# Eight cores of a hybrid attention layer: the state values, rows and first projection weights of the sample stage are requested during the latent stage, which also does the state softmax

## The diff under test

The tiles for the state values, the samples' own rows, biases, head masks and softmax are laid out for both stages. SyncE requests the small tiles behind the last window, the projection weights of columns 0 and 1 once head 7's queries are made, and the values once 48 of the 64 units have been weighed (the values lie over the `v` tile of heads 0, 1, 4 and 5). The state softmax moves to ticks 57 to 60 of the latent stage and its two zero fills to tick 49. The sample stage keeps `values()` and what follows it, without two waits on transfers there and without one spare matmul. The output stage loads columns 2 to 7.

```diff
@@ -1244,8 +1247,8 @@
         wk, wv = keep["wk"], keep["wv"]
         q = [m.sb(f"q_{h}", [P, 2, OWN], F32R) for h in ("hi", "lo")]
         k = [[m.sb(f"k{b}_{h}", [P, SEQ], F32R) for h in ("hi", "lo")] for b in range(2)]
-        v_hi = m.sb("v_hi", [P, 2, BLOCKS_K, 3, HD], F32R)
-        v_lo = m.sb("v_lo", [P, 2, BLOCKS_K, 3, HD], F32R)
+        v_hi = [keep["v0"][0], m.sb("v1_hi", [P, BLOCKS_K, 3, HD], F32R)]
+        v_lo = [keep["v0"][1], m.sb("v1_lo", [P, BLOCKS_K, 3, HD], F32R)]
...
+        s = {n: m.sem(n) for n in (
+            "st_turned", "negated", "a_exped", "scaled", "p_turned", "zeroed")}
+        small_in = keep["small_in"]
...
+        STATE = (H - 1) * NU + 1
...
+                for tk in range(DT):
+                    src = t["hs"][tk, :].rearrange("(w g h d) -> h w g d", w=3, g=NG, h=H)
+                    sp.dma_start(row_[tk * H:(tk + 1) * H, :, :, :], src).then_inc(small_in, 16)
+                sp.dma_start(bias[:, :, :], t["sample_alibi"]).then_inc(small_in, 16)
+                for q4 in range(DT):
+                    sp.dma_start(keep["sample_heads"][q4 * R:(q4 + 1) * R, :], t["sample_heads"])\
+                        .then_inc(small_in, 16)
+
+                sp.wait_ge(j_ready, J_AT["q", H - 1] + 1)
+                for c in range(2):
+                    load_projections(sp, t, keep, c)
+
+                sp.wait_ge(pv_ready, (H - 2) * NU)
+                for tk in range(DT):
+                    for g in range(NG):
+                        for lo, hi, src in window_rows(t, tk, g, 1):
+                            sp.dma_start(keep["sample_v"][tk][lo:hi, g, :], src).then_inc(keep["sample_v_in"], 16)
+
             @block.gpsimd
             def _(pool):
                 pool.memset(ones[:, :], 1.0).then_inc(ones_set, 1)
...
@@ -1517,6 +1543,9 @@
                         products(WINDOW_AT[tick])
                     if tick == GATHER_TICK:
                         gather_pages()
+                    if tick == STATE - 8:
+                        pool.memset(own2[:, :], 0.0).then_inc(s["zeroed"], 1)
+                        pool.memset(pz[:, :, :, :], 0.0).then_inc(s["zeroed"], 1)
 
                 each_tick(body)
                 for arrived in keep["pages_in"]:
...
@@ -1612,6 +1641,17 @@
                         exps(tick)
                     if tick == 0:
                         rotated_keys(1)
+                    if tick == STATE + 1:
+                        act.wait_ge(s["negated"], 1)
+                        act.activation(sr[:, :], sr[:, :], ACT.Exp, bias=stat[:, 1:2], accum_out=stat[:, 2:3])\
+                            .then_inc(s["a_exped"], 1)
+                    if tick == STATE + 3:
+                        act.wait_ge(s["p_turned"], 1)
+                        act.wait_ge(s["zeroed"], 2)
+                        for tk in range(DT):
+                            r = slice(tk * H, (tk + 1) * H)
+                            act.activation(pz[:, :, tk, r],
+                                           A[1][:, 0:NG * R].rearrange("p (g r) -> p g r", g=NG)[:, :, r], ACT.Copy)
                     for task in SIDE[tick]:
                         if task[0] == "weigh":
                             act.wait_ge(exp_in, task[1] + 1)
...
@@ -1780,6 +1820,36 @@
                     dve.wait_ge(a_ready, n + 1)
                     dve.tensor_tensor(uT[:, 0:4, cols], A[n % 2][:, :].rearrange("p (c n) -> p c n", c=4),
                                       gates[:, 0:4, cols], ALU.mult).then_inc(a_out, 1)
+
+                def own_scores():
+
+                    dve.wait_ge(small_in, 16 * (2 * DT + 1))
+                    dve.wait_ge(dotted, len(WINDOWS))
+                    then(dve.tensor_tensor(own3, row_[:, 0, :, :], row_[:, 1, :, :], ALU.mult))
+                    then(dve.tensor_reduce(stat[:, 0:NG], own3, AX.X, ALU.add))
+                    then(dve.tensor_scalar(sr[:, NG * P:NG * P + NG], stat[:, 0:NG], A_SCALE, None, ALU.mult))
+
+                def state_maxima():
+                    dve.wait_ge(s["st_turned"], 1)
+                    then(dve.scalar_tensor_tensor(sr[:, 0:NG * P], A[0][0:R, 0:NG * P], A_SCALE,
+                                                  bias[:, :, :].rearrange("p g k -> p (g k)"), ALU.mult, ALU.add))
+                    then(dve.tensor_reduce(stat[:, 0:1], sr[:, :], AX.X, ALU.max))
+                    dve.tensor_scalar(stat[:, 1:2], stat[:, 0:1], -1.0, None, ALU.mult).then_inc(s["negated"], 1)
+
+                def state_shares():
+                    dve.wait_ge(s["a_exped"], 1)
+                    then(dve.reciprocal(stat[:, 3:4], stat[:, 2:3]))
+                    dve.tensor_scalar(sr[:, :], sr[:, :], stat[:, 3:4], None, ALU.mult).then_inc(s["scaled"], 1)
+
+                def own_shares():
+                    dve.wait_ge(s["scaled"], 1)
+                    for g in range(NG):
+                        last = dve.tensor_scalar(own3[:, g, :], row_[:, 2, g, :], sr[:, NG * P + g:NG * P + g + 1], None,
+                                                 ALU.mult)
+                    then(last)
+                    dve.wait_ge(s["zeroed"], 1)
+                    then(dve.tensor_tensor(own2[0:R, :], own3[:, 0, :], own3[:, 1, :], ALU.add))
+                    then(dve.tensor_tensor(own2[0:R, :], own2[0:R, :], own3[:, 2, :], ALU.add))
 
                 def body(tick):
                     if tick < 0:
...
@@ -1807,6 +1877,13 @@
                         scores_of_window(WINDOW_AT[tick - 2])
                     if tick == TABLE_TICK:
                         places()
+                    if tick == STATE:
+                        own_scores()
+                        state_maxima()
+                    if tick == STATE + 2:
+                        state_shares()
+                    if tick == STATE + 3:
+                        own_shares()
 
                 each_tick(body)
 
...
@@ -1998,6 +2075,17 @@
                             row(task)
                         elif task[0] == "turn":
                             turn(task)
+                    if tick == STATE:
+                        pe.wait_ge(dotted, len(WINDOWS))
+                        pe.wait_ge(a_out, len(A_AT))
+                        for g in range(NG):
+                            last = pe.transpose(A[0][0:R, g * P:(g + 1) * P], st[:, g, :], ident[:, :])
+                        last.then_inc(s["st_turned"], 1)
+                    if tick == STATE + 2:
+                        pe.wait_ge(s["scaled"], 1)
+                        for g in range(NG):
+                            last = pe.transpose(A[1][:, g * R:(g + 1) * R], sr[:, g * P:(g + 1) * P], ident[0:R, 0:R])
+                        last.then_inc(s["p_turned"], 1)
 
                 each_tick(body)
 
...
@@ -2049,87 +2128,24 @@
         OL = m.ps("OL", [P, 512])
         A = m.ps("A", [P, 512])
         W = m.ps("W", [P, 512])
-        tS, tP, tO, pO = A[:, 0:NG * P], A[:, NG * P:NG * P + NG * R], A[:, NG * P + NG * R:512], V[:, :]
-
-        v_in = [m.sem(f"v_in{u}") for u in range(DT)]
+        tO, pO = A[:, 0:R], V[:, :]
+
+        v_in = keep["sample_v_in"]
         s = {n: m.sem(n) for n in (
-            "bias_in", "row_in", "heads_in", "st_turned", "biased", "own_scored", "own_put",
-            "maxed", "negated", "a_exped", "inverted", "scaled", "p_turned", "pT_out", "own_mult", "own_added",
-            "own_turned", "o_chosen", "pv_ready", "o_added", "selfm", "a_gated", "b_gated", "ones_set",
-            "zeroed", "n_ready", "new_out", "topped", "top_turned", "rmaxed", "rmax_wide", "mb_turned", "mb_out",
-            "centred", "exped", "p_summed", "folded_set", "ol_ready", "ol_inverted", "ol_scaled", "ol_turned", "olT_out",
-            "ob_ready")}
-
-        def load_values(eng, tokens):
-            for tk in tokens:
-                for g in range(NG):
-                    for lo, hi, src in window_rows(t, tk, g, 1):
-                        eng.dma_start(v[tk][lo:hi, g, :], src).then_inc(v_in[tk], 16)
+            "o_chosen", "pv_ready", "o_added", "a_gated", "b_gated", "ones_set", "own_turned", "n_ready", "new_out",
+            "topped", "top_turned", "rmaxed", "rmax_wide", "mb_turned", "mb_out", "centred", "exped", "p_summed",
+            "folded_set", "ol_ready", "ol_inverted", "ol_scaled", "ol_turned", "olT_out", "ob_ready")}
 
...
@@ -2175,16 +2190,12 @@
                     .then_inc(s["centred"], 1)
                 dve.tensor_tensor(sx[0:DT, NPG, :], sx[0:DT, NPG, :], mb[0:DT, :], ALU.subtract)\
                     .then_inc(s["centred"], 1)
-                own_scores()
-                maxima()
-                shares()
                 dve.wait_ge(s["exped"], 1)
...
@@ -2194,21 +2205,11 @@
 
             @block.scalar
             def _(act):
-                load_values(act, (0,))
                 act.wait_ge(s["top_turned"], 1)
                 act.wait_ge(s["mb_turned"], 1)
                 act.activation(mb[:, :], N[:, P * 2:P * 2 + R], ACT.Copy).then_inc(s["mb_out"], 1)
```

(78 more changed lines are left out.)

## What the kernel has to compute

```python
def _dilated_sample(q, k_all, v_all, n_buf, window, dil, slopes):
    ...
    s = jnp.einsum('bthd,btjhd->bhtj', q, kg).astype(jnp.float32) * A_SCALE + bias[:, None, :]
    s = jnp.where(valid, s, -jnp.inf)
    lse = jax.nn.logsumexp(s, axis=-1)
    p = jnp.exp(s - lse[..., None]).astype(vg.dtype)
    o = jnp.einsum('bhtj,btjhd->bthd', p, vg)
    return o, jnp.moveaxis(lse, 1, 2)

def _combine_groups(outs, lses):
    o = jnp.stack(outs)
    w = jax.nn.softmax(jnp.stack(lses), axis=0).astype(o.dtype)
    y = jnp.einsum('gbsh,gbshd->bshd', w, o)
    return y.reshape(y.shape[0], y.shape[1], A_WIDTH)

def _mla_sample(q_nope, q_pe, c_kv, k_pe, ckv_past, kpe_past, w_uk, w_uv):
    ...
    p = jax.nn.softmax(s, axis=-1).astype(c_kv.dtype)
    o_lat = (jnp.einsum('bhtk,bkc->bthc', p[..., :P], ckv_past)
             + jnp.einsum('bhtk,bkc->bthc', p[..., P:], c_kv))
    o = jnp.einsum('bthc,chd->bthd', o_lat, w_uv)
    return o.reshape(Bd, T, H * B_VDIM)

def _merge(x, oa, za, ob, zb, ma, mb, w_proj_a, w_proj_b, w_out, g_post):
    pa = (oa * jax.nn.silu(za)) @ w_proj_a
    pb = (ob * jax.nn.silu(zb)) @ w_proj_b
    m = jax.nn.sigmoid(ma) * pa + jax.nn.sigmoid(mb) * pb
    return x + rms_norm(m @ w_out, g_post)
```

## Where the time went without the edit

| what | value |
|---|---|
| time, three runs | 776.5 us median (772.57, 776.5, 777.11) |
| the profiled execution's own time | 780.7 us |
| its span on the slowest core (7) | 778.9 us |
| spans of the eight cores | 759.4 to 778.9 us |
| PE busy | 713.8 us, 92% of the span |
| DVE, ACT, POOL busy | 409.3, 345.6, 189.5 us |
| granted TensorE clock, mean of core 7 | 0.957 |
| sample stage on core 7, first to last instruction | 681.9 to 705.8 us |

### Its profile

One profiled execution on the slowest core, in us unless ns is written; L12 is line 12 of the kernel. 1 busy time (PEld: TensorE's weight loads), 2 busy tenths in 40 slices (PEclk: granted clock), 3 DMA queues, 4 the chain that ended last, 5 costly groups with the idle time before them and its releaser, 6 DMA issues. The chain is left out here.

```text
span 778.9 us, 13048 instructions; the slowest of 8 cores (759.4 to 778.9 us)
## 1 busy us (share of the span) xinstructions
PE 713.8 (92%) x4808; PEld 633.9 (81%) x4808; DVE 409.3 (53%) x935; ACT 345.6 (44%) x766; POOL 189.5 (24%) x208
## 2 busy tenths in 40 slices
PE   6799999989999999999999978999999699868996
PEld 3689999889999998989999945788888589835882
DVE  3477576332233323555445456688888451455634
ACT  4477675443423223444434345565465343313422
POOL 0111111110000101111111244656555332131440
PEclk9999999999999999999999999999999875977999
DMA  6656644468627272497444233021112400066711
GB/s 172 173 172 171 181 121 125 106 168 186 169 82 161 68 188 71 126 182 194 119 116 100 66 105 114 1 54 30 56 54 54 164 28 1 1 196 222 215 51 55
DMA packets 70516, 89.93 MB, mean 115 GB/s; under 512 B 9975, under 2 KB 55919, under 8 KB 70148
## 3 DMA queue, kind: packets, MB, share of 16 engines
q1 hardware_dynamic: 62326, 54.23, 26.6%
q0 software_dynamic: 6608, 32.38, 15.8%
q10 hardware_dynamic: 1520, 2.49, 1.1%
HBM read 83.79 MB, written 16.30 MB: 129 GB/s over the span
## 5 line engine op out<-in xcount | busy, mean ns | idle before, releaser
L107 PE MATMUL dil_J<-early_xT_hi,early_xd_hi 128*128 128x260 f32 (+5 forms) x480 | 160.2, 334 | 1.9 <-PEq L233 1.9
L108 PE MATMUL dil_J<-early_xT_lo,early_xd_hi 128*128 128x260 f32 (+5 forms) x480 | 149.3, 311 | 0.0
L109 PE MATMUL dil_J<-early_xT_hi,early_xd_lo 128*128 128x260 f32 (+5 forms) x480 | 149.3, 311 | 0.0
L107 PEld LDWEIGHTS dil_J<-early_xT_hi,early_xd_hi 128*128 128x128 f32 x480 | 90.4, 188 | 5.7 <-issue 2.0
L108 PEld LDWEIGHTS dil_J<-early_xT_lo,early_xd_hi 128*128 128x128 f32 x480 | 90.5, 188 | 3.5
L109 PEld LDWEIGHTS dil_J<-early_xT_hi,early_xd_lo 128*128 128x128 f32 x480 | 90.3, 188 | 1.9
L1488 POOL TENSOR_TENSOR mla_p_lo<-mla_p,mla_p_hi 128x512 fp32r<-128x512 f32 (+1 forms) x64 | 71.4, 1126 | 75.6 <-ACT mla_p_hi L1591 73.5
L793 POOL DMA_DIRECT2D scr_oa<-dil_rec x22 | 14.0, 642 | 181.8 <-DVE dil_rec L1046 181.8
L107 PE MATMUL front_gp<-early_xT_hi,front_w 128*128 128x260 f32 x192 | 55.9, 291 | 2.2 <-ACT all_gates L390 2.2
L131 POOL DMA_DIRECT2D all_raw<-in_w_in x26 | 23.1, 890 | 138.0 <-DVE front_w L502 115.5
L109 PE MATMUL front_gp<-early_xT_hi,front_w 128*128 128x260 f32 x192 | 54.3, 283 | 0.0
(11 more groups left out here) (334 smaller groups left out, 1869.4 us busy)
## 6 DMA issues: line engine op xcount, KB each, us to landing
all_raw<-in_w_in POOLq DMA_DIRECT2D x26, 512.0 KB, 4.9
dil_raw<-in_w_in SPq DMA_DIRECT2D x18, 512.0 KB, 6.4
front_xin<-in_x SPq DMA_DIRECT2D x16, 512.0 KB, 4.8
all_raw<-in_w_in SPq DMA_DIRECT2D x16, 512.0 KB, 6.0
out_oraw<-in_w_out SPq DMA_DIRECT2D x8, 512.0 KB, 4.6
out_win_sample<-in_state_win POOLq DMA_DIRECT2D x2, 1984.0 KB, 16.3
mla_window<-scr_hs SPq DMA_DIRECT2D x12, 256.0 KB
mla_window<-in_state_win SPq DMA_DIRECT2D x9, 256.0 KB
```

The lines of the kernel that those rows point to most:

```text
L107: pe.matmul(out, w[0], x[0], start=first, stop=False)
L108: pe.matmul(out, w[0], x[1], start=False, stop=False)
L109: return pe.matmul(out, w[1], x[0], start=False, stop=last)
```

## On the chip

Run time went down by 0.79%.

The changed kernel takes 0.9921 of the time of the kernel before, 95% interval 0.9892 to 0.9949. That is about 6.2 us less (0.0079 of 779.12 us), by the interval 4.0 to 8.4 us. The medians are 772.36 us and 779.12 us, of 16 runs each. Some runs of both kernels fell into a slower state of the chip, which the ratio leaves out and the medians do not.

What follows compares the result with a forecast made beforehand. In the sample stage TensorE was taken as bound by chains of small steps and by transfers. Gains of 8 and 1.5 us less a 1.5 us charge made about 8 us, giving 768.0 us, range 761.0 to 776.0.

Steps and rivals of the forecast that it cites:

- The sample stage, forecast 8 us: Sample stage: weighing of the state values starts earlier and runs at the full clock, together about 8 us saved.
- the start: Sample stage: weighing of the state values begins at about 691.1 instead of 696.4 us, 5.3 us saved.
- the clock: Sample stage: the weighing follows page matmuls at full clock, its 5.35 us falling to about 2.7, another 2.6 us saved.
- The latent stage, a charge of 1 to 2 us: Latent stage, ticks 57 to 60: added transposes and waits between TensorE, VectorE and ScalarE cost 1 to 2 us.
- The output stage, forecast 1 to 2 us: Output stage: early weights of columns 0 and 1 cut part of the 1.76 us first-product wait, 1 to 2 us saved.
- The way to the slower side: Latent ticks 57 to 60: new waits keep or bring clock 0.50, costing 16 us, about 785 us; slower had chance 0.09.

## Looking back

### Why the prediction was right, and where a step of it was off

The prediction was 768.0 us, 8.5 us or 1.1% less than 776.5, with a range of 761 to 776. Measured were 772.36 us against 779.12; the ratio is 0.8% less, with an interval of 0.5 to 1.1%. So the time lies in the range and the way is right, but the outcome held likeliest, faster by over 1% (0.54), is not what the mean shows: it lies within 1% (0.37).

**The main cause.** The kernel became faster because the state values are now in place when TensorE has weighed the pages. With the requests moved early and the softmax left where it was, the sample stage fell from 24.97 to 17.29 us; with everything moved but the values' requests it stayed at 24.12; with all moved it is 16.55. The prediction had read this from one bracket, 2.74 us of waiting for the state values' transfer ahead of their weighing, and from the granted clock of 0.50 behind it.

**The sample stage, forecast 8 us.** It gave 8.4 us in the mean of eight cores. Both parts came: the weighing starts 9.2 to 9.6 us into the stage, where it started at 14.1 to 18.7, and takes 2.78 us instead of 4.3 to 5.4, now that it follows other matmuls at the clock of 1.00 instead of a wait. On core 7, from which the prediction was made, the start gave 5.1 us (5.3 forecast) and the clock 2.6 us (2.6 forecast); in the mean of the eight cores the start gave more, 5.9 us, and the clock less, 2.0, and it is luck that the two differences cancel.

**The latent stage, a charge of 1 to 2 us.** From tick 57 of the latent stage's 68, where the moved softmax starts, to the sample stage the least core took 30.04 us before and 30.96 after. In the mean of all cores but those at the low clock for most of this stretch it is 30.77 and 31.10, as three of these six took 31.4 to 31.6 before. At the low clock it grew from 40.3 and 40.8 to 42.8. So the charge was 0.3 to 0.9 us at the full clock, below the forecast, and about 2 us at the low one. Most of it is TensorE's own work: on core 4 its busy time in the stretch rose from 26.00 to 26.65 us. The two groups of transposes on core 6, at the low clock:

```profile
638.28 0.84 PE L2082 MATMUL mla_A<-all_ident,late_st 128*32 128x128 f32 x3
649.94 0.52 PE L2087 MATMUL mla_A<-all_ident,late_sr 32*128 32x32 f32 x3
```

What the prediction did not see is that this charge buys nothing that these runs show: the softmax move takes 0.7 us from the sample stage (17.29 less 16.55) and costs 0.4 us here in the mean and 0.9 on the least cores, and without it the kernel took 0.987 of the time before, against 0.992 with it, intervals that overlap. It had priced the softmax and the requests as one.

**The output stage, forecast 1 to 2 us: the step that missed.** The mean gain is 0.6 us, and by core the stage takes 69.8 to 75.8 us, where it took 72.2 to 73.9. This stage takes its projection weights in eight columns. The forecast was that part of the wait for the first output product goes, with the weights of columns 0 and 1 in place and 1 MB less to load. That product does come 2.5 us earlier after the stage's start, but the wait gave only 0.5 of it (1.59 to 1.07 us in the mean). Another 0.7 us is a wait for column 1's weights, 0 to 2.0 us before and none after, and 1.0 us is the stage's opening group of matmuls, 5.09 us in the mean before and 4.14 after; the granted clock of the stage's first 4 us was 0.50 to 0.54 before and 0.50 to 1.00 after.

What follows loses most of this again, as the loads do not come earlier by as much: column 2's weights land 14.7 us into the stage in the mean before and 13.9 after. They are requested behind 2.5 MB of others, and of these the prediction counted only what was taken away. That was 0.5 MB and not 1 MB: the kernel before requested column 0's weights in the sample stage, and they had landed before the output stage began (on core 7 the DMA share is 0.00 from 700 to 704 us, and the stage starts at 706.18). The chain of waits on core 1 after the change (start, duration, what):

```profile
687.38 12.39 DMA all_raw<-in_w_proj_b
699.80 1.06 ACT out_w_hi L2338
700.89 1.24 DVE out_w_lo L2372
702.13 0.04 issue
702.17 0.58 PE out_pr L107
```

The weights take 12.39 us to land, and TensorE waits 3.88 us for them. The mean wait there is 2.0 us over the eight cores, with 3.45 to 3.88 us on three. On core 1 the clock then falls to 0.50 (the last three figures of a row are the granted clock, the DMA share and GB/s):

```profile
696.00:700.00 4.00, 2.29 (x10) 1.51 (x8) 0.00 (x0) 0.20 (x1) 0.00 (x0) 1.00 1.11 346
700.00:704.00 4.00, 1.83 (x8) 1.83 (x9) 3.03 (x4) 1.91 (x2) 1.13 (x1) 0.67 0.55 178
704.00:708.00 4.00, 4.00 (x20) 3.90 (x19) 1.45 (x2) 2.32 (x3) 1.26 (x2) 0.50 0.70 232
```

The DMA engines are busy all through the first of these stretches (share 1.11) while TensorE has little to do. With the 1.5 MB of norm weights and x, needed only at the end, requested behind column 3's weights, that wait is gone on every core: column 2's weights are taken up 9.7 to 10.7 us into the stage, where they landed at 12.1 to 15.8. The stage then takes 70.6 us in the mean of one execution, against 72.3, and 70.0 against 72.0 without the cores that were at the low clock ahead of it. The Trainium skill ("DMA: Bandwidth & Descriptors", section "Two DMAs through the same engine are not ordered") says that descriptors of one queue of a DMA engine start in order; the traces agree in so far as SyncE's queue carries all of these loads and the wait of up to 3.88 us went with 1.5 MB less ahead in it.

**The sum.** 8.4 and 0.6 us gained and 0.3 to 0.9 lost make 8.1 to 8.7 us on the mean core of the profiles. The forecast's 1.5 us of gain in the output stage and 1.5 us of charge in the latent one were both too large and cancelled. The time fell by 6.2 us, 4.0 to 8.4. The time is that of the slowest core, and the other runs show that this core gained less than the mean one. In 12 of 13 runs of the kernel before, taken later beside the experiments, the mean core's span was 768.7 us and the slowest core's 776.9; in the changed kernel's 11 runs behind the ratio they were 759.3 and 769.1. So the mean core gained 9.4 us and the slowest 7.8, in runs that were not taken side by side. Two things that pick the slowest core are seen: the low clock in the last latent ticks adds 10 to 12 us to whichever core meets it (one core of eight after, two before), and a core with the long wait for column 2 loses 2 us or more. How much of the gap each of these takes is not settled.

**The way to the slower side**, a low clock brought on or kept by new waits in ticks 57 to 60, did not show. Seven of eight cores take at most 0.3 us more there than the least. On the eighth, core 6, the granted clock is 1.00 from 620 to 624 us and 0.50 from 624 to 628, ahead of its tick 57 at 631.60. Over all the profiles of this case the low clock held for most of this stretch on 2 of 16 cores without the softmax in it and on 4 of 32 with it.

### What to carry to other kernels

Read the bracket of the first instruction that is late: if a transfer ended its wait, request that transfer earlier, and price the work that seems to stand beside it on its own, as it may have been hidden behind the transfer all along. A wait taken away in front of matmuls can pay twice, by its length and by the clock behind it. When a stage is made to start sooner, look at the order of its own loads: what is needed last must not stand ahead of what is needed next.

### What the runs showed of the hardware that was not expected

The first loads of the output stage do not move at the same rate on all cores. In the second stretch of 4 us of that stage the three cores with the long waits moved 210 to 232 GB/s, the other five 277 to 348, with the DMA engines busy 0.85 to 1.10 of the time on all eight. Before the change all eight moved 262 to 356 there. It is not a matter of certain cores: the long wait is on cores 1, 2 and 6 here, on core 3 (4.44 us) with the softmax left in the sample stage, and on core 5 (3.68 us) with the state values requested late. What slows them is left open.
